# An eight-core encoder block: first input weights loaded by k-steps with the tokens, own squares on ScalarE, own sums on VectorE

## The chip, the cores and the metric

The kernel runs on all eight cores of one Trainium2 chip, in one launch and with no exchange between cores: each core computes its own tokens. The metric is the device time of the slowest core in microseconds, the median of the runs shown.

## What is computed

The reference is one encoder layer on two sequences (2048 and 1024 tokens of 1024 channels), in float32. Cut to what matters here:

```
def encoder_layer(x, norm1_g, w_in, w_fourier, w_pool, pool_scale, w_out, norm2_g, w_gate, w_up, w_down):
    h = rmsnorm(x, norm1_g)
    z = h @ w_in
    za = z[..., :A_WIDTH].reshape(b, s, A_HEADS, A_HEAD_DIM)      # 4 heads of 128: Fourier mixing
    zb = z[..., A_WIDTH:].reshape(b, s, B_GROUPS, B_GROUP_DIM)    # 4 groups of 128: centred pooling
    ya = fourier_mix(za, w_fourier).reshape(b, s, A_WIDTH)
    yb = pool_mix(zb, w_pool, pool_scale).reshape(b, s, B_WIDTH)
    x = x + jnp.concatenate([ya, yb], axis=-1) @ w_out
    h = rmsnorm(x, norm2_g)
    return x + (jax.nn.silu(h @ w_gate) * (h @ w_up)) @ w_down    # a final rmsnorm follows
```

## The kernel before, in words

**Tokens and tiles.** A core owns 384 tokens in six blocks of 64; with a halo for the pooling windows a block is 80 wide, all six 480 (WIDE). Channels lie on the 128 partitions, so x transposed is xt, eight k-steps of 128 x 480. A weight tile is 128 x 1024: eight 128 x 128 pieces, one for each k-step. Float32 products are made of rounded parts: ScalarE rounds a value to its high part (w_hi, xt_hi), VectorE subtracts to get the rest (w_lo, xt_lo), and TensorE adds three matmuls, high x high, high x low, low x high (`three`, lines 877 to 881).

**The head.** TensorE first runs WARM_UP (17) matmuls of ones (line 895), then the four pooling groups of w_in. Groups 0 to 2 (HALVED = 3) go k-step by k-step together, nine matmuls a k-step (lines 897 to 908; 396, 408 and 432 columns), then group 3 as a tile of its own, 24 matmuls of 480 columns (line 911, "tile 3" here). Loads are issued by SyncE's queue (SP) in the order of lines 371 to 381: first halves of w tiles 0 to 2 (columns 0 to 511, that is k-steps 0 to 3), second halves, and xt in five parts of 1, 1, 2, 2 and 2 k-steps (XT_PARTS), interleaved by hand. ScalarE (lines 562 to 576) and VectorE (lines 734 to 748) round and subtract in an order of their own, each piece behind its load.

**The own sum.** The pooling groups need rstd of the core's own tokens, own_rstd. The sum over channels of xt squared is made in two steps: k-step by k-step on the same partition into own_sum (128 x 480), then one matmul with ones over the partitions (line 915) into bank 4. Squares of k-steps 0 to 2 and most additions are on GpSimd (lines 419 to 434), squares of k-steps 3 to 7 on ScalarE (line 558, in place over xt_raw), one addition of two pairs on VectorE (line 754).

**The transform.** The Fourier heads are a transform of all tokens, 24 chunks of 128 tokens. For each chunk `dft(j)` (lines 918 to 932) issues eight matmuls, one for each k-step f, of the raw x chunk with a table of 130 columns, into bank f; three passes of eight chunks accumulate. Before this the table is scaled by the tokens' rstd: ScalarE squares each chunk with an accumulated sum (`square`) and takes roots for batches of two chunks, VectorE does `variance` and `scale_tables` (lines 698 to 715), so TensorE waits once every two chunks (tab_scaled). Banks 0 to 3 hold the pooling groups first, so chunk 0 waits for ScalarE's `stage_zb` (zb_staged) there, and bank 4 holds the own sum, so f = 4 waits for own_var (own_norm). FIRST_ORDER is the order of f in the first chunk of a pass.

**VectorE between batches.** After batch 0 VectorE makes own_var from bank 4 (line 760), after batches 1 to 4 a quarter of own_rstd each (lines 761 to 766). When the last quarter is there, GpSimd multiplies zb by own_rstd (line 477, four operations) and does the pooling windows.

**x chunks.** x_raw has 14 slots. The last three lie over xt_raw, so chunk 11's load waits until the own sum is done (line 391), and with it everything behind it on SP's queue; from chunk 14 on, a load waits for the chunk that used its slot (chunk_used).

Of the kernel before, what the change touches and what calls it, by code (L numbers as in the profile page):

```python
# [28 lines left out]
P = 128  # L29
# [63 lines left out]
FIRST_ORDER = (7, 0, 1, 2, 5, 6, 4, 3)  # L93
# [11 lines left out]
HALVED = 3  # L105
FIRST, SECOND = slice(0, D // 2), slice(D // 2, D)
# [6 lines left out]
STAGE_ZB_AFTER_CHUNK = {0: (0, 1), 1: (2,), 3: (3,)}  # L113
# [6 lines left out]
WARM_UP = 17  # L120
OWN_ON_GPSIMD, OWN_ADDED_ON_VECTOR = 3, 2
# [49 lines left out]
def encoder(nc, xt, xown, x, table, shares, gains, eye, chan, wf, wp, w_in, w_out, w_gate, w_up, w_down, out):  # L171
    with ExitStack() as ctx:
# [45 lines left out]
        own_sq, own_sum = (sb(f"own_{n}", [P, WIDE], at=window_at + 4 * WIDE * i) for i, n in enumerate(("sq", "sum")))  # L218
# [76 lines left out]
        def pool_gain(g):  # L295
# [17 lines left out]
        first_loaded = [sem(f"first_loaded{i}") for i in range(HALVED)]  # L313
        first_hi_done, first_ready = sem("first_hi_done"), sem("first_ready")
        eps_made = sem("eps_made")
        roots_warm, own_squared, own_pairs = sem("roots_warm"), sem("own_squared"), sem("own_pairs")
        ones_made, own_sq_chain, own_sum_made, own_norm = (
            sem("ones_made"), sem("own_sq_chain"), sem("own_sum_made"), sem("own_norm"))
# [32 lines left out]
        OWN_STEPS = 2 * OWN_ON_GPSIMD - 1 + OWN_ADDED_ON_VECTOR + 1  # L351

        with nc.Block() as block:
            @block.sync
            def _(sp):
# [9 lines left out]
                def load_first(i):  # L365
                    sp.dma_start(w_raw[i][:, FIRST], source(i)[:, FIRST]).then_inc(first_loaded[i], DMA)  # L366

                def load_second(i):
                    sp.dma_start(w_raw[i][:, SECOND], source(i)[:, SECOND]).then_inc(w_loaded[i], DMA)
# [12 lines left out]
                for j in range(CHUNKS):  # L382
# [7 lines left out]
                    if j == X_RAW - X_OVER_XT:  # L390
                        sp.wait_ge(own_sq_chain, OWN_STEPS)
# [25 lines left out]
            def _(pool):  # L417

                pool.wait_ge(xt_ready, KT - 2)
                for k in range(OWN_ON_GPSIMD):  # L420
                    into = own_sq if k else own_sum
                    if k:
                        pool.wait_ge(own_sq_chain, 2 * k - 1)
                    pool.tensor_tensor(into[:, :], xt_raw[:, k, :], xt_raw[:, k, :], ALU.mult).then_inc(own_sq_chain, 1)
                    if k:
                        pool.wait_ge(own_sq_chain, 2 * k)
                        pool.tensor_tensor(own_sum[:, :], own_sum[:, :], own_sq[:, :], ALU.add).then_inc(own_sq_chain, 1)
                for n, k in enumerate((KT - 1, OWN_ON_GPSIMD, OWN_ON_GPSIMD + 1)):
                    if k == KT - 1:
                        pool.wait_ge(own_squared, KT - OWN_ON_GPSIMD)  # L430
                    else:
                        pool.wait_ge(own_pairs, 1)
                    pool.wait_ge(own_sq_chain, 2 * OWN_ON_GPSIMD - 1 + n)
                    pool.tensor_tensor(own_sum[:, :], own_sum[:, :], xt_raw[:, k, :], ALU.add).then_inc(own_sq_chain, 1)
# [75 lines left out]
            def _(act):  # L510
# [56 lines left out]
                for k in range(1, 4):  # L567
                    round_xt(k)
# [107 lines left out]
            def _(dve):  # L676
# [62 lines left out]
                for k in range(1, 4):  # L739
                    rest_of_xt(k)  # L740
# [367 lines left out]
```

## Time and profile before

| | |
|---|---|
| median of 3 runs | 421.28 us (420.38 to 421.74) |
| the profiled execution, its time | 420.73 us |
| span of its slowest core (core 5) | 418.9 us |
| spans of the eight cores | 417.9 to 418.9 us |
| TensorE busy (matmul, weight load) | 97%, 96% of the span |
| VectorE, ScalarE, GpSimd busy | 54%, 43%, 22% |
| granted TensorE clock, means of the cores | 0.991 to 0.999 |
| moved by DMA | 62.97 MB, 150 GB/s over the span |

The page tells of one execution, on its slowest core. Times are microseconds from the start of the span. TensorE's matmuls overlap each other, so its busy time is not its work at peak; what counts is when it starts each piece and what it waited for. A float32 matmul without the three parts (the transform, the own sum) shows as two records. The granted clock is 1.00 at 2.4 GHz and 0.50 at 1.2 GHz.

### The profile page before, as it was taken

To read this page: it belongs to the slowest core of one execution; us is meant where nothing else is said; L and a number is where in the kernel's file an instruction comes from. 1 tells how busy PE (TensorE), PEld (TensorE's weight loads), DVE (VectorE), ACT (ScalarE), POOL (GpSimd) and SP (SyncE) were. 2 spreads that over 40 slices of the span, in tenths; PEclk is the share of its full clock that TensorE was granted. 3 is DMA by queue.
4 is the path that set the end of the run, shared out by engine and by line. 5 is a ranking of instruction groups with operands and counts; after the bars stand their busy time and mean duration, and the time that the engine had idled before them with its cause. 6 is when DMAs were issued, how large, how long until landed. Compare 5 with 4: busy or idle time off the path is not lost.

```text
span 418.9 us, 6109 instructions; the slowest of 8 cores (417.9 to 418.9 us)
## 1 busy us (share of the span) xinstructions
PE 407.6 (97%) x2466; PEld 400.9 (96%) x2466; DVE 224.3 (54%) x343; ACT 180.0 (43%) x269; POOL 93.3 (22%) x98
## 2 busy tenths in 40 slices
PE   7899999999999999999999999999999999999993
PEld 6689999999999999999999999999999999999992
DVE  3788877887498566545354545444543332333203
ACT  4688674945343244443434343434333333232401
POOL 0360698000298010100100110011000011101201
PEclk9999999999999999999999999999999999999999
DMA  7999999363064234543434342434343444342003
GB/s 178 305 317 325 322 330 324 128 201 101 18 186 152 100 101 152 152 137 115 143 109 147 105 150 101 151 101 152 92 135 107 133 138 132 103 132 86 2 0 150
DMA packets 19755, 62.97 MB, mean 150 GB/s; under 512 B 2320, under 2 KB 4496, under 8 KB 19600
## 3 DMA queue, kind: packets, MB, share of 16 engines
q1 hardware_dynamic: 19584, 62.58, 47.6%
q8 instruction: 19, 0.31, 0.3%
q14 instruction: 8, 0.07, 0.0%
q10 hardware_dynamic: 144, 0.01, 0.0%
HBM read 61.01 MB, written 1.57 MB: 149 GB/s over the span
## 4 chain that ended last, share of the span: by engine, by line
PE 93%; DMA 3%; DVE 1%; SPq 1%; ACT 1%; issue 0%; POOL 0%; POOLq 0%; ACTq 0%
PE bank L879 27%; PE bank L880 27%; PE bank L881 27%; PE bank L927 10%; DMA w_raw<-in_w_in 3%; DVE w_lo L729 1%; SPq L363 0%; PE bank L959 0%; PE bank L1042 0%; DVE w_lo L680 0%; DVE n_lo L831 0%; SPq L366 0%; PE bank L1031 0%; ACT w_hi L518 0%; POOL y_out L507 0%
## 5 line engine op out<-in xcount | busy, mean ns | idle before, releaser
L680 DVE TENSOR_TENSOR w_lo<-w_raw,w_hi 128x1024 fp32r<-128x1024 f32 (+1 forms) x81 | 99.9, 1235 | 128.8 <-ACT w_hi L518 128.8
L518 ACT ACTIVATE w_hi<-w_raw 128x1024 fp32r<-128x1024 f32 (+1 forms) x81 | 83.9, 1037 | 84.4 <-PE bank L881 83.3
L879 PE MATMUL bank<-n_hi,w_hi 128*128 128x384 f32 x352 | 118.0, 335 | 0.3 <-DVE n_lo L831 0.3
L881 PE MATMUL bank<-n_hi,w_lo 128*128 128x384 f32 x352 | 117.6, 334 | 0.0
L880 PE MATMUL bank<-n_lo,w_hi 128*128 128x384 f32 x352 | 117.6, 334 | 0.0
L879 PEld LDWEIGHTS bank<-n_hi,w_hi 128*128 128x128 f32 x352 | 66.1, 188 | 0.7 <-DVE n_lo L831 0.6
L880 PEld LDWEIGHTS bank<-n_lo,w_hi 128*128 128x128 f32 x352 | 66.1, 188 | 0.1
L881 PEld LDWEIGHTS bank<-n_hi,w_lo 128*128 128x128 f32 x352 | 66.1, 188 | 0.0
L881 PE MATMUL bank<-h_hi,w_lo 128*128 128x384 f32 x176 | 58.8, 334 | 0.0
L879 PE MATMUL bank<-h_hi,w_hi 128*128 128x384 f32 x176 | 58.8, 334 | 0.0
L880 PE MATMUL bank<-h_lo,w_hi 128*128 128x384 f32 x176 | 58.8, 334 | 0.0
L499 POOL TENSOR_TENSOR silu_r<-silu,rstd 128x384 f32<-128x384 f32 x22 | 22.3, 1012 | 158.4 <-ACT silu L653 158.4
L927 PEld LDWEIGHTS bank<-tab,x_raw 128*128 128x128 f32 x384 | 43.1, 191 | 0.6 <-issue 0.4
L927 PE MATMUL bank<-tab,x_raw 128*128 128x130 f32 x384 | 43.3, 275 | 0.0
L879 PEld LDWEIGHTS bank<-h_hi,w_hi 128*128 128x128 f32 x176 | 33.0, 188 | 0.0
L880 PEld LDWEIGHTS bank<-h_lo,w_hi 128*128 128x128 f32 x176 | 33.0, 188 | 0.0
L881 PEld LDWEIGHTS bank<-h_hi,w_lo 128*128 128x128 f32 x176 | 33.0, 188 | 0.0
L653 ACT ACTIVATE silu<-gate_in 128x384 f32<-128x384 f32 x22 | 11.6, 525 | 40.4 <-DVE gate_in L845 40.4
L486 POOL TENSOR_TENSOR sq<-res 128x384 f32<-128x384 f32 x13 | 15.7, 1207 | 59.2 <-DVE res L862 55.9
L656 ACT ACTIVATE h_hi<-prod 128x384 fp32r<-128x384 f32 x22 | 11.6, 526 | 38.7 <-DVE prod L851 38.7
L528 ACT ACTIVATE junk<-x_raw 128x1024 bf16<-128x1024 f32 x24 | 25.3, 1054 | 6.8 <-DMA x_raw<-in_x 6.0
L879 PE MATMUL bank<-y_hi,w_hi 128*128 128x384 f32 x64 | 21.4, 334 | 0.0
(138 smaller groups left out, 469.7 us busy)
## 6 DMA issues: line engine op xcount, KB each, us to landing
x_raw<-in_x SPq DMA_DIRECT2D x24, 512.0 KB, 15.6
w_raw<-in_w_gate SPq DMA_DIRECT2D x22, 512.0 KB, 4.0
w_raw<-in_w_up SPq DMA_DIRECT2D x22, 512.0 KB, 4.0
w_raw<-in_w_down SPq DMA_DIRECT2D x16, 512.0 KB, 3.9
w_raw<-in_w_out SPq DMA_DIRECT2D x8, 512.0 KB, 4.9
w_raw<-in_w_down SPq DMA_DIRECT2D x8, 384.0 KB, 3.3
w_raw<-in_w_in SPq DMA_DIRECT2D x5, 512.0 KB, 14.3
w_raw<-in_w_in SPq DMA_DIRECT2D x6, 256.0 KB, 8.1
```

The source lines that it names most:

```text
L486: pool.tensor_tensor((sq if d else sq_sum)[:, :], res[:, d, :], res[:, d, :], ALU.mult).then_inc(sq_chain, 1)
L499: pool.tensor_tensor(silu_r[f % 2][:, :], silu[f % 2][:, :], rstd[:, :], ALU.mult).then_inc(silu_scaled, 1)
L518: act.activation(w_hi[i % SPLIT][:, 0:n], w_raw[i % RAW][:, 0:n], ACT.Copy).then_inc(w_hi_done, 1)
L528: act.activation(junk[:, :], x_raw[j % X_RAW][:, :], ACT.Square, accum_out=sums[:, j:j + 1]).then_inc(squares_done, 1)
L653: act.activation(silu[f % 2][:, :], gate_in[f % 2][:, :], ACT.Silu).then_inc(silu_done, 1)
L656: act.activation(h_hi[:, f, :], prod[f % 2][:, :], ACT.Copy).then_inc(h_hi_done, 1)
L680: dve.tensor_tensor(w_lo[i % SPLIT][:, 0:n], w_raw[i % RAW][:, 0:n], w_hi[i % SPLIT][:, 0:n].bitcast(F32), ALU.subtract).then_inc(w_ready, 1)
L729: dve.tensor_tensor(w_lo[i][:, SECOND], w_raw[i][:, SECOND], w_hi[i][:, SECOND].bitcast(F32), ALU.subtract).then_inc(w_ready, 1)
L879: pe.matmul(into, hi, m_hi, start=first, stop=False)
L880: pe.matmul(into, hi, m_lo, start=False, stop=False)
L881: return pe.matmul(into, lo, m_hi, start=False, stop=last)
L927: mm = pe.matmul(spectrum(f)[:, :, r, :], x_raw[j % X_RAW][:, f * P:(f + 1) * P], tab[:, j, :].rearrange("p (a t) -> p a t", a=2), start=f ...
```

## The change

w_raw, w_hi and w_lo become one array each, so that three tiles can be loaded, rounded and subtracted by one instruction. The loads of w tiles 0 to 2 follow XT_PARTS: one DMA for all three tiles and the columns of 1, 1, 2, 2 and 2 k-steps, each followed by its part of xt. A row of such a DMA is 512 bytes (one k-step) or 1 KB (two) of a tile's 4 KB. ScalarE squares all eight own k-steps, four of them among the roundings; VectorE sums them in three instructions behind tile 3's remainder. The own sum's matmul comes behind chunk 0 without its f = 4, chunk 1 without its f = 4 follows, then f = 4 of both; the passes' other first chunks take f in order. zb of group 3 is staged a chunk earlier, and there are 14 warm-up matmuls.

```
-FIRST_ORDER = (7, 0, 1, 2, 5, 6, 4, 3)
+FIRST_ORDER = (7, 5, 6, 0, 1, 2, 3)
-STAGE_ZB_AFTER_CHUNK = {0: (0, 1), 1: (2,), 3: (3,)}
+STAGE_ZB_AFTER_CHUNK = {0: (0, 1), 1: (2,), 2: (3,)}
-WARM_UP = 17
+WARM_UP = 14
...
     # SyncE
-                load_first(0)
-                load_xt(0)
-                load_first(1)
-                load_first(2)
-                load_xt(1)
-                load_xt(2)
-                load_second(0)
-                load_xt(3)
-                load_second(1)
-                load_second(2)
-                load_xt(4)
+                def load_first(part):
+                    at = slice(P * XT_PARTS[part][0], P * XT_PARTS[part][1])
+                    tiles = w_in[HEADS:HEADS + TOGETHER, :, at].rearrange("g p c -> p g c")
+                    sp.dma_start(w_raws[:, 0:TOGETHER, at], tiles).then_inc(first_loaded[part], DMA)
+                for part in range(len(XT_PARTS)):
+                    load_first(part)
+                    load_xt(part)
...
                     if j == X_RAW - X_OVER_XT:
-                        sp.wait_ge(own_sq_chain, OWN_STEPS)
+                        sp.wait_ge(own_added, OWN_STEPS)
...
     # GpSimd: squares and sums of lines 419 to 434 are taken out
...
     # ScalarE
                 round_first(1)
+                round_xt(1)
                 round_first(2)
-                for k in range(1, 4):
-                    round_xt(k)
-                round_second(0)
+                round_xt(2)
+                round_xt(3)
+                square_own(0)
+                square_own(1)
+                round_first(3)
                 round_xt(4)
                 round_xt(5)
-                round_second(1)
-                round_second(2)
+                square_own(2)
+                square_own(3)
+                round_first(4)
                 round_xt(6)
                 round_xt(7)
                 round_w(GROUPS - 1)
-                for k in range(OWN_ON_GPSIMD, KT):
+                for k in range(4, KT):
                     square_own(k)
...
     # VectorE, behind rest_of_w(GROUPS - 1)
+                dve.wait_ge(own_squared, KT)
+                add_own(xt_raw[:, 0:4, :], xt_raw[:, 0:4, :], xt_raw[:, 4:8, :], 0)
+                add_own(xt_raw[:, 0:2, :], xt_raw[:, 0:2, :], xt_raw[:, 2:4, :], 1)
+                add_own(own_sum[:, :], xt_raw[:, 0, :], xt_raw[:, 1, :], 2)
...
     # TensorE, behind tile 3
-                pe.wait_ge(own_sq_chain, OWN_STEPS)
-                pe.matmul(bank[4][:, 0:WIDE], ones[:, :], own_sum[:, :], start=True, stop=True).then_inc(own_sum_made, 1)
-                for j in range(CHUNKS):
-                    dft(j)
+                dft(0, FIRST_ORDER)
+                pe.wait_ge(own_added, OWN_STEPS)
+                pe.matmul(bank[4][:, 0:WIDE], ones[:, :], own_sum[:, :], start=True, stop=True).then_inc(own_sum_made, 1)
+                dft(1, FIRST_ORDER)
+                dft(0, (4,)).then_inc(chunk_used, 1)
+                dft(1, (4,)).then_inc(chunk_used, 1)
+                for j in range(2, CHUNKS - 1):
+                    dft(j, range(KT)).then_inc(chunk_used, 1)
+                dft(CHUNKS - 1, range(KT))
```

## Rows read from the trace of the kernel before

**Rows 1.** The page's chain that ended last: share of the span by engine.

```profile
PE 93%; DMA 3%; DVE 1%; SPq 1%; ACT 1%; issue 0%; POOL 0%; POOLq 0%; ACTq 0%
```

**Rows 2.** The chain in order of time, core 5: start us, us, what.

```profile
4.73 11.73 DMA w_raw<-in_w_in
...
31.14 0.81 PE bank L915 x2
31.95 17.87 PE bank L927 x160
49.85 25.29 PE bank L927 x224
```

**Rows 3.** Groups by form, TensorE, 7.1 to 26 us: busy, mean ns, idle.

```profile
L879 PE MATMUL bank<-xt_hi,w_hi 128*128 128x396 f32 x8 | 3.1, 386 | 1.3 <-DVE xt_lo L685 1.3
L879 PE MATMUL bank<-xt_hi,w_hi 128*128 128x432 f32 x8 | 3.1, 386 | 1.4 <-DVE w_lo L725 0.9 <-DVE w_lo L729 0.5
L879 PE MATMUL bank<-xt_hi,w_hi 128*128 128x408 f32 x8 | 3.1, 383 | 0.9 <-DVE w_lo L729 0.7 <-DVE w_lo L725 0.2
```

**Rows 4.** Timeline of TensorE, core 5: start us, us, what, idle and releaser.

```profile
13.54 0.45 PE L879 MATMUL bank<-xt_hi,w_hi 128*128 128x396 f32 x1 [0.47 <-DVE xt_lo L685]
...
24.03 0.34 PE L879 MATMUL bank<-xt_hi,w_hi 128*128 128x396 f32 x1
...
25.75 0.38 PE L879 MATMUL bank<-xt_hi,w_hi 128*128 128x480 f32 x1
```

**Rows 5.** Timeline of ScalarE in the head, core 5.

```profile
9.59 0.70 ACT L522 ACTIVATE xt_hi<-xt_raw,gain 128x480 fp32r<-128x480 f32 x1 [0.43 <-DMA xt_raw<-in_xt]
12.04 1.28 ACT L522 ACTIVATE xt_hi<-xt_raw,gain 128x480 fp32r<-128x480 f32 x2 [1.76 <-DMA xt_raw<-in_xt]
...
19.93 1.06 ACT L518 ACTIVATE w_hi<-w_raw 128x1024 fp32r<-128x1024 f32 x1 [0.28 <-DMA w_raw<-in_w_in]
```

**Rows 6.** DMA view, the stretches 4 to 12 us and 12 to 18.4 us.

```profile
DMA packets 814, 1.75 MB, mean 219 GB/s; under 512 B 90, under 2 KB 279, under 8 KB 814
...
DMA packets 851, 2.16 MB, mean 338 GB/s; under 512 B 96, under 2 KB 202, under 8 KB 851
```

**Rows 7.** Timelines of ScalarE (first row) and VectorE: prices of squares and remainders.

```profile
20.90 2.57 ACT L558 ACTIVATE xt_raw<-xt_raw 128x480 f32<-128x480 f32 x5
...
4.59 0.69 DVE L725 TENSOR_TENSOR w_lo<-w_raw,w_hi 128x512 fp32r<-128x512 f32 x1 [3.55 <-ACT w_hi L550]
...
17.15 2.66 DVE L729 TENSOR_TENSOR w_lo<-w_raw,w_hi 128x512 fp32r<-128x512 f32 x2 [0.35 <-ACT w_hi L554]
...
87.02 1.22 DVE L680 TENSOR_TENSOR w_lo<-w_raw,w_hi 128x1024 fp32r<-128x1024 f32 x1
```

**Rows 8.** Timelines of VectorE and GpSimd (last row) between own sum and chunk 10.

```profile
31.99 0.66 DVE L760 TENSOR_SCALAR own_var<-bank 128x480 f32<-128x480 f32 x1 [1.72 <-PE bank L915]
32.56 0.16 DVE L702 TENSOR_SCALAR chunk_var<-sums 128x2 f32<-128x2 f32 x1
...
33.61 0.43 DVE L715 TENSOR_TENSOR tab<-tab,chunk_rstd 128x260 f32<-128x260 f32 x1
...
48.47 1.33 DVE L715 TENSOR_TENSOR tab<-tab,chunk_rstd 128x260 f32<-128x260 f32 x1
...
45.45 4.06 POOL L477 TENSOR_TENSOR zb<-zb,own_rstd 128x396 f32<-128x396 f32 x4 [15.73 <-DVE own_rstd L696]
```

**Rows 9.** Stretches, cores 6, then 5: busy by engine, PEclk, DMA, GB/s.

```profile
8.40:10.20 1.80, 0.21 (x3) 0.01 (x1) 0.75 (x2) 1.23 (x2) 0.00 (x0) 1.00 0.98 356
...
10.84:12.50 1.66, 1.66 (x7) 1.65 (x6) 1.01 (x2) 1.66 (x3) 0.00 (x0) 0.50 0.90 202
12.50:14.25 1.75, 1.75 (x7) 1.64 (x6) 0.94 (x2) 0.72 (x3) 0.00 (x0) 0.50 1.01 255
14.25:16.00 1.75, 1.75 (x11) 1.69 (x10) 1.68 (x3) 1.71 (x4) 0.24 (x1) 1.00 0.98 329
...
8.40:10.20 1.80, 0.93 (x4) 0.56 (x4) 0.69 (x1) 1.25 (x2) 0.00 (x0) 1.00 1.03 245
```

More of the change, by code:

```diff
@@ L188, in sb @@
             return nc.alloc_sbuf_tensor_at(name, shape, dt, offset=at)
-        w_raw = [sb(f"w_raw{i}", [P, D]) for i in range(RAW)]
-        w_hi = [sb(f"w_hi{i}", [P, D], F32R) for i in range(SPLIT)]
-        w_lo = [sb(f"w_lo{i}", [P, D], F32R) for i in range(SPLIT)]
+        w_raws = sb("w_raw", [P, RAW, D])
+        w_his = sb("w_hi", [P, SPLIT, D], F32R)
+        w_los = sb("w_lo", [P, SPLIT, D], F32R)
+        w_raw = [w_raws[:, i, :] for i in range(RAW)]
+        w_hi = [w_his[:, i, :] for i in range(SPLIT)]
+        w_lo = [w_los[:, i, :] for i in range(SPLIT)]
         res = sb("res", [P, KT, OWN])
@@ L217, in encoder @@
         window_at = mixing_at + 4 * GROUPS * WIDE
-        own_sq, own_sum = (sb(f"own_{n}", [P, WIDE], at=window_at + 4 * WIDE * i) for i, n in enumerate(("sq", "sum")))
+        own_sum = sb("own_sum", [P, WIDE], at=window_at)
         d_at = window_at + 8 * WIDE
@@ L417, in _ @@
             def _(pool):
[L419 to L434, printed above, removed]
                 chain = [0]
@@ L514, in round_w @@
                     n = tile_columns(i)
-                    act.wait_ge(w_loaded[i % RAW], DMA * (i // RAW + 1))
+                    act.wait_ge(w_loaded[i % RAW], DMA * (i // RAW + (i % RAW >= TOGETHER)))
                     if i >= SPLIT:
@@ L546, in round_spectrum, with round_first @@
                                    scale=g1(f)).then_inc(s_hi_done, 1)
-                def round_first(i):
-                    act.wait_ge(first_loaded[i], DMA)
-                    act.activation(w_hi[i][:, FIRST], w_raw[i][:, FIRST], ACT.Copy).then_inc(first_hi_done, 1)
-                def round_second(i):
-                    act.wait_ge(w_loaded[i], DMA)
-                    act.activation(w_hi[i][:, SECOND], w_raw[i][:, SECOND], ACT.Copy).then_inc(w_hi_done, 1)
+                def round_first(part):
+                    at = slice(P * XT_PARTS[part][0], P * XT_PARTS[part][1])
+                    act.wait_ge(first_loaded[part], DMA)
+                    rounded = act.activation(w_his[:, 0:TOGETHER, at], w_raws[:, 0:TOGETHER, at], ACT.Copy)
+                    if part < len(XT_PARTS) - 1:
+                        rounded.then_inc(first_hi_done, 1)
+                    else:
+                        rounded.then_inc(w_hi_done, TOGETHER)
                 def square_own(k):
@@ L737, in _ @@
                 rest_of_first(1)
+                rest_of_xt(1)
                 rest_of_first(2)
-                for k in range(1, 4):
-                    rest_of_xt(k)
-                rest_of_second(0)
+                rest_of_xt(2)
+                rest_of_xt(3)
+                rest_of_first(3)
                 rest_of_xt(4)
                 rest_of_xt(5)
-                rest_of_second(1)
-                rest_of_second(2)
+                rest_of_first(4)
                 rest_of_xt(6)
@@ L912, in _, with dft @@
                      lambda k: with_halo(xt_lo[:, k, :], GROUPS - 1), range(KT), True, True).then_inc(w_used, 1)
-                pe.wait_ge(own_sq_chain, OWN_STEPS)
-                pe.matmul(bank[4][:, 0:WIDE], ones[:, :], own_sum[:, :], start=True, stop=True).then_inc(own_sum_made, 1)
-                def dft(j):
+                def dft(j, fs):
                     r, first, last = j // PASS, j % PASS == 0, j % PASS == PASS - 1
                     pe.wait_ge(tab_scaled, j // BATCH + 1)
-                    for f in FIRST_ORDER if first else range(KT):
+                    for f in fs:
                         if j == 0:
```

59 lines of the change are left out of this document (28 added, 31 removed).

## The prediction

> **What bounds the kernel now.** The chain of waits comes first: TensorE holds 93% of the chain that ends last [rows 1], so the kernel can move only where TensorE stands still, and the diff touches nothing behind chunk 1 of the transform. Read in order of time, the chain has one transfer of 11.73 us at the head, the matmul of the own sum at 31.14, and a piece of 160 weight-load-and-matmul pairs (chunks 0 to 9, two pairs to a matmul, 17.87 / 80 = 0.223 us each) that breaks off at 49.85 [rows 2]. In the head, 7.1 to 26 us, the idle time of TensorE sums to 1.3 + 1.4 + 0.9 = 3.6 us, all ahead of the first matmul of a set of three and released by VectorE's remainders [rows 3]. TensorE's timeline then gives the pace: a k-step of three groups takes 25.75 - 24.03 = 1.72 us when nothing is late; tile 3 runs from 25.75 without a gap to the own sum's matmul at 31.14, 5.4 us for its 24 matmuls [rows 2, 4]. ScalarE's timeline says who is late: it starts each rounding of xt at the landing, 9.59, 12.04, then 19.93 for tile 3 [rows 5]. So the head is paced by transfers. They run at 219 GB/s from 4 to 12 us and at 338 GB/s from 12 to 18.4 us [rows 6].
>
> **The loads.** In the old order xt's third part is complete after 256 + 240 + 256 + 256 + 240 + 480 = 1728 KB, in the new one after 192 + 240 + 192 + 240 + 384 + 480 = 1728 KB: the same. xt's second part comes after 864 KB instead of 1248, at 219 GB/s some 1.8 us earlier. So k-steps 0 and 1 move forward, k-step 2 does not. With every transfer as quick per byte as now, k-step 1 would start at 9.59 - 1.8 + 1.5 = 9.3 (1.5 us is landing to first matmul, 12.04 to 13.54 [rows 4, 5]) and end at 11.0; k-step 2 would start at 13.54 again. From there TensorE no longer waits for second halves of weights.
>
> New are rows of 512 bytes (two parts) and 1 KB (three) in place of 2 KB: 1152 packets instead of 384 ahead of the end of xt's third part. No row shows such rows alone. Lower end: nothing. Upper end: if a packet cost the same whatever its length, 8 us x 16 / 814 = 157 ns [rows 6], 768 more on 16 engines would cost 7.5 us. I take 0.6 us, near the lower end, because the next stretch moved more packets a microsecond, and longer ones (851 in 6.4 us [rows 6]): their count isn't what sets the time. The Trainium skill's "DMA: Bandwidth & Descriptors" (Why small descriptors are slow) speaks against the change: a fixed overhead of some 3 bus cycles a packet. By that page 512 bytes would cost 19 cycles in place of 16.75: an estimate of 13% on 384 KB, 0.25 us, and a sum 0.35 us lower; no row here shows it.
>
> K-step 2 then starts at 14.1. Six k-steps take 10.3 us, and I add 0.3 us for k-steps 4 and 6, where ScalarE's two squares (0.51 us each, 2.57 / 5 [rows 7]) stand ahead of the rounding of weights. Tile 3 starts at 24.8 instead of 25.75: **1.0 us gained**. GpSimd is idle in the head now, so VectorE's remainders are not stretched: 128x512 took 0.69 us without it and 2.66 / 2 = 1.33 us beside it [rows 7]. This is inside the 1.0 us.
>
> **The clock.** Between the end of k-step 1 (11.0, or 11.4 with the small rows) and k-step 2 (14.1) TensorE stands still for some 2.7 us. Core 5 had nothing so long; core 6 came nearest: from 8.4 to 10.2 its TensorE was busy 0.21 of 1.80 us, and from 10.84 the granted clock was 0.50, 1.2 instead of 2.4 GHz, for both rows up to 14.25; then 1.00. Core 5, busy 0.93 us in the same 1.80, kept 1.00 [rows 9]. At half clock 7 matmuls went in 1.66 us, at full 11 in 1.75 [rows 9]. Lower end: nothing, the fall misses. Upper end: half of 14.25 - 10.84, 1.7 us. I take **1.5 us lost**, near the upper end, because with eight cores the slowest sets the time and the new wait is longer than core 6's; some of the fall lies inside the wait itself. Behind k-step 2 nothing absorbs it.
>
> **The own sum.** Eight squares on ScalarE (three more, 3 x 0.51), four of them in its waits for transfers; the GpSimd chain goes, VectorE gets three sums of 1920, 960 and 480 columns. From 0.69 us at 512 and 1.22 at 1024 [rows 7], about 1 ns a column plus 0.16: 2.2 + 1.2 + 0.7 = 4.1 us. Do they hide? Tile 3's weights land at 19.93 + 0.9; rounding 1.06, four squares 2.1, sums 4.1, then variance, root and scaling of the first tables, 1.5 us by batch 1 (32.56 to 33.61 + 0.43 [rows 8]): ready at 29.7. TensorE ends tile 3 at 31.14 - 1.0 = 30.1, or 31.6 with the clock. So they cost nothing, covered by tile 3, with 0.4 us of room; past that, each microsecond delays chunk 0 by one. The SyncE queue, which holds x chunk 11 and all loads behind it for the own sum, gets free earlier; no matmul waits for those loads, so no gain.
>
> The matmul of the own sum (0.81 us [rows 2]) moves behind seven matmuls of chunk 0, 7 x 0.223 = 1.56 us. TensorE loses nothing there. But VectorE's work behind it hangs on it: own_var at 31.99, then five batches of tables interleaved with four pieces of own_rstd, without a gap, to the tables of chunks 10 and 11, done at 48.47 + 1.33 = 49.80. TensorE starts chunk 10 at 49.85 [rows 2, 8]: this chain already sets the pace. Its last batch is stretched by GpSimd's four products from 45.45 [rows 8], which start when the last piece is ready and so move along with it. From the own sum's end to chunk 10 stay 17.9 us. TensorE now has only 9 + 64 matmuls, 16.3 us, to fill them: the work taken forward comes back as a wait of **1.56 us** ahead of chunk 10. The second chunk's bank 4 waits for own_var, 0.7 us after the matmul, covered by seven matmuls of chunk 1.
>
> Three fewer warm-up matmuls and the earlier staging of zb cost nothing: the first end before the first landing is rounded, the second is covered by six matmuls of chunk 0.
>
> **The sum,** against this execution (span 418.9, its time 420.73): -1.0 + 1.5 + 1.56 = +2.1 us. The runs' median is 421.28, 0.55 above it; I put the change on the median: **423.4 us**.
>
> **Rivals.** A measurement of this kernel tells 0.3%, 1.3 us, from no change: faster is below 420.0, slower above 422.5.
> - *The clock holds.* Core 5 kept it through its own, shorter waits [rows 9], and the new wait may pass like them. Then +0.6: 421.9, no difference. Against it: the wait is longer than the one that cost core 6 its clock.
> - *The transfers run at the later rate from the start* (faster). If the slow first stretch came from the order of the pieces, 1.75 MB at 338 instead of 219 GB/s bring all landings 2.8 us forward [rows 6]. K-step 2 starts at 10.7, tile 3 ends at 26.7, the tables are ready by then, no long wait, no fall: -4.4 + 1.56 = -2.8, 418.5. It decides once xt's third part lands before 10.8. Against it: xt and w came slowly in every kind of piece up to 12 us.
> - *Small rows cost more.* A third of the upper end is 2.5 us in place of 0.6: 425.3. Landings and squares move together, so no other cover helps.
> - *The move of the matmul isn't felt*: VectorE's chain gets shorter by what GpSimd no longer does beside it, and the wait ahead of chunk 10 stays away. Then +0.6, 421.9. Against it: GpSimd's work in the chain is the four products, which the diff doesn't touch.
>
> **Chances.** The forecast 0.42, small rows 0.16, clock holds 0.25, move not felt 0.05, transfers quicker 0.12. So slower 0.58, same 0.30, faster 0.12. The likeliest case alone reaches from 422.6 to 424.6 (0 to 1.2 us for the small rows, 1.2 to 1.7 for the clock). The range runs from 420.2, which leaves out most of the quick transfers, to 425.4, which leaves out half of the dear small rows.
>
> **What would show it.** Right: in TensorE's timeline a wait of 2.5 to 3.5 us ahead of k-step 2; on some cores a granted clock of 0.50 behind it; tile 3 starting near 24.8 on cores that keep the clock; own_var some 2.5 us after the end of tile 3; a wait of 1.5 us on VectorE's tables ahead of chunk 10. Wrong: ScalarE's third part of xt before 11 us, no wait ahead of chunk 10, or the sums of VectorE releasing chunk 0.

## The result, and the profile after

The changed kernel took **441.15 us** (median of 6 runs, 440.88 to 441.75), the kernel before in the same set 421.66 us (6 runs, 420.38 to 422.77): ratio 1.0474, 95% interval 1.0445 to 1.0502. Slower, and almost 16 us above the upper end of the forecast range.

In some executions of these programs two neighbouring cores go to a granted clock of 0.81, for some 160 us in every profile that holds it, which costs about 20 us; in this set that was so for 24 of the 32 pairs of cores in the changed kernel's 8 executions, in each of them for at least one pair. On chips 12, 0 and 6 the same kernel stood at 421.38, 421.52 and 421.98 us, 0.1 to 0.2% above the kernel before (below); which chip this first set ran on is not on record.

The cores view of the profiled execution shows the split at once; its columns are the span and the mean granted clock:

```profile
core 0: 418.9 us, clock 0.999
core 1: 418.6 us, clock 0.996
core 2: 438.7 us, clock 0.928
core 3: 438.7 us, clock 0.930
core 4: 439.1 us, clock 0.926
...
core 7: 438.3 us, clock 0.929
```

Cores 0 and 1 do the same work in 418.9 and 418.6 us, as the kernel before did in 417.9 to 418.9. The page of core 4 says when the others lose their time, and that TensorE holds the chain as before (the granted clock in tenths over 40 slices; shares of the chain that ended last, answering to [rows 1]):

```profile
PEclk9899988888888888888899999999999999999999
...
PE 92%; DVE 3%; DMA 2%; ACT 1%; issue 1%; SPq 0%; POOL 0%; POOLq 0%; DVEq 0%; ACTq 0%
```

Fifteen slices in a row show an 8. The stretches of core 4 fix the edges (busy us of PE, PEld, DVE, ACT, POOL, then the granted clock, the DMA share and GB/s):

```profile
8.00:10.84 2.84, 1.10 (x7) 0.72 (x6) 1.28 (x2) 1.22 (x3) 0.00 (x0) 1.00 1.05 292
10.84:14.25 3.41, 3.41 (x11) 2.83 (x10) 2.29 (x3) 2.46 (x5) 0.00 (x0) 0.50 0.93 284
14.25:18.00 3.75, 3.75 (x21) 3.65 (x20) 2.23 (x4) 3.75 (x7) 0.00 (x0) 1.00 1.02 347
...
49.00:54.80 5.80, 4.57 (x40) 4.57 (x41) 5.32 (x13) 4.58 (x11) 5.56 (x9) 1.00 1.01 327
54.80:80.00 25.20, 25.20 (x190) 25.20 (x189) 14.89 (x31) 11.82 (x22) 16.59 (x23) 0.81 0.88 290
80.00:150.00 70.00, 70.00 (x357) 68.67 (x356) 48.90 (x78) 31.83 (x54) 20.37 (x15) 0.81 0.35 106
150.00:214.80 64.80, 64.80 (x329) 64.46 (x329) 32.08 (x40) 22.52 (x30) 7.07 (x7) 0.81 0.33 106
214.80:300.00 85.20, 85.20 (x493) 85.20 (x493) 39.91 (x51) 32.57 (x41) 10.13 (x10) 1.00 0.41 127
```

And the same stretches of core 0, which kept its clock:

```profile
10.84:14.25 3.41, 1.79 (x10) 1.39 (x9) 2.06 (x3) 2.28 (x5) 0.00 (x0) 1.00 1.01 289
...
54.80:80.00 25.20, 25.20 (x209) 24.90 (x208) 18.66 (x38) 15.18 (x30) 16.34 (x23) 1.00 0.88 289
80.00:150.00 70.00, 69.72 (x403) 68.45 (x402) 51.30 (x79) 31.78 (x51) 21.71 (x16) 1.00 0.36 113
150.00:214.80 64.80, 64.80 (x376) 64.80 (x375) 34.39 (x45) 26.19 (x34) 8.14 (x8) 1.00 0.44 138
214.80:300.00 85.20, 85.20 (x493) 85.20 (x492) 39.84 (x51) 32.46 (x42) 11.12 (x11) 1.00 0.39 127
```

From 54.8 to 214.8 us core 4 records 190 + 357 + 329 = 876 matmuls, core 0 209 + 403 + 376 = 988. Compared matmul by matmul, core 4 starts the same one 0.4 us behind core 0 at the beginning of the stretch, 20.2 us behind at its end, and 20.2 us behind until the last: some 140 us of work took 160, 0.88 of the pace. Behind 214.8 us both record 493. The other five slow cores enter between 53.9 and 54.6 us and leave at 214.2 to 214.9. So the whole loss of 20 us lies in that one stretch.

What the prediction was about stands ahead of it. TensorE's timeline of core 4, answering to [rows 4] and to the last row of [rows 2]:

```profile
10.54 0.46 PE L866 MATMUL bank<-xt_hi,w_hi 128*128 128x396 f32 x1 [1.74 <-DVE xt_lo L664]
...
24.41 0.38 PE L866 MATMUL bank<-xt_hi,w_hi 128*128 128x480 f32 x1
...
50.23 5.00 PE L910 MATMUL bank<-tab,x_raw 128*128 128x130 f32 x42 [1.34 <-DVE tab L694]
```

The waits of the head now stand ahead of k-steps 0, 1 and 2 alone (here 0.93 us ahead of k-step 0 and 1.74 us ahead of k-step 1; on core 0 1.36, 0.28 and 1.62 us ahead of the three), tile 3 starts at 24.41 instead of 25.75 on the slowest core, and a new wait stands ahead of chunk 10. Over the eight cores tile 3 starts at 23.80 us in the mean (25.07 before), chunk 10 at 49.62 (49.17). ScalarE's timeline of core 4, answering to [rows 5], and the DMA view of its stretches 4 to 12 and 12 to 18.4 us, answering to [rows 6]:

```profile
9.03 0.69 ACT L496 ACTIVATE xt_hi<-xt_raw,gain 128x480 fp32r<-128x480 f32 x1 [0.96 <-DMA xt_raw<-in_xt]
...
12.19 1.28 ACT L496 ACTIVATE xt_hi<-xt_raw,gain 128x480 fp32r<-128x480 f32 x2 [0.95 <-DMA xt_raw<-in_xt]
...
19.18 1.04 ACT L492 ACTIVATE w_hi<-w_raw 128x1024 fp32r<-128x1024 f32 x1
20.13 2.07 ACT L533 ACTIVATE xt_raw<-xt_raw 128x480 f32<-128x480 f32 x4
```

```profile
DMA packets 1407, 1.78 MB, mean 222 GB/s; under 512 B 77, under 2 KB 1244, under 8 KB 1407
...
DMA packets 1022, 2.12 MB, mean 331 GB/s; under 512 B 79, under 2 KB 629, under 8 KB 1022
```

1407 packets took the place of 814 at the same 220 GB/s, and xt's third part is rounded from 12.19 us instead of 12.04. Last, VectorE's timeline around the wait and GpSimd's, answering to [rows 8]:

```profile
32.22 0.66 DVE L747 TENSOR_SCALAR own_var<-bank 128x480 f32<-128x480 f32 x1 [4.54 <-PE bank L918]
...
48.86 1.32 DVE L694 TENSOR_TENSOR tab<-tab,chunk_rstd 128x260 f32<-128x260 f32 x1
...
45.85 4.04 POOL L451 TENSOR_TENSOR zb<-zb,own_rstd 128x396 f32<-128x396 f32 x4 [45.43 <-DVE own_rstd L675]
```

From own_var to the tables of chunk 10 it is 50.18 - 32.22 = 17.96 us (49.80 - 31.99 = 17.81 before [rows 8]): the chain kept its length. It started later against TensorE: own_var begins 32.22 - 24.41 = 7.81 us behind the start of tile 3, before 31.99 - 25.75 = 6.24 us.

### The profile page after: what moved, and what is told of

The parts are those of the page before. It is cut to its first block, busy times and chain, and to the rows that moved or that the text cites. A ratio compares the mean times of both kernels' runs of the same rounds, so it can differ in the third digit from the quotient of the medians.

```text
span 439.1 us, 6097 instructions; the slowest of 8 cores (418.6 to 439.1 us)
## 1 busy us (share of the span) xinstructions
PE 427.6 (97%) x2460; PEld 421.8 (96%) x2460; DVE 221.4 (50%) x344; ACT 180.7 (41%) x271; POOL 81.9 (19%) x90
## 4 chain that ended last, share of the span: by engine, by line
PE 92%; DVE 3%; DMA 2%; ACT 1%; issue 1%; SPq 0%; POOL 0%; POOLq 0%; DVEq 0%; ACTq 0%
PE bank L866 28%; PE bank L867 28%; PE bank L868 28%; PE bank L910 7%; DMA xt_raw<-in_xt 2%; DVE tab L694 1%; DVE own_tmp L669 1%; ACT junk L502 1%; PE bank L948 0%; PE bank L1031 0%; DVE chunk_rstd L675 0%; DVE chunk_rstd L673 0%; DVE chunk_rstd L671 0%; PE bank L1020 0%; POOL y_out L481 0%
## 5 line engine op out<-in xcount | busy, mean ns | idle before, releaser
L866 PE MATMUL bank<-n_hi,w_hi 128*128 128x384 f32 x352 | 122.1, 347 | 0.0
L867 PE MATMUL bank<-n_lo,w_hi 128*128 128x384 f32 x352 | 121.6, 346 | 0.0
L868 PE MATMUL bank<-n_hi,w_lo 128*128 128x384 f32 x352 | 121.6, 345 | 0.0
L866 PEld LDWEIGHTS bank<-n_hi,w_hi 128*128 128x128 f32 x352 | 69.8, 198 | 0.3 <-issue 0.2
L867 PEld LDWEIGHTS bank<-n_lo,w_hi 128*128 128x128 f32 x352 | 69.8, 198 | 0.2 <-issue 0.2
L868 PEld LDWEIGHTS bank<-n_hi,w_lo 128*128 128x128 f32 x352 | 69.8, 198 | 0.0
L910 PEld LDWEIGHTS bank<-tab,x_raw 128*128 128x128 f32 x384 | 47.3, 206 | 2.3 <-DVE tab L694 1.9
L910 PE MATMUL bank<-tab,x_raw 128*128 128x130 f32 x384 | 47.7, 291 | 1.5 <-DVE tab L694 1.3
L635 ACT ACTIVATE h_hi<-prod 128x384 fp32r<-128x384 f32 x22 | 11.6, 526 | 38.7 <-DVE prod L838 38.7
L460 POOL TENSOR_TENSOR sq<-res 128x384 f32<-128x384 f32 x13 | 14.1, 1082 | 62.5 <-DVE res L849 55.9
L866 PE MATMUL bank<-y_hi,w_hi 128*128 128x384 f32 x64 | 23.6, 368 | 0.0
```

The source lines that it names most:

```text
L460: pool.tensor_tensor((sq if d else sq_sum)[:, :], res[:, d, :], res[:, d, :], ALU.mult).then_inc(sq_chain, 1)
L635: act.activation(h_hi[:, f, :], prod[f % 2][:, :], ACT.Copy).then_inc(h_hi_done, 1)
L866: pe.matmul(into, hi, m_hi, start=first, stop=False)
L867: pe.matmul(into, hi, m_lo, start=False, stop=False)
L868: return pe.matmul(into, lo, m_hi, start=False, stop=last)
L910: mm = pe.matmul(spectrum(f)[:, :, r, :], x_raw[j % X_RAW][:, f * P:(f + 1) * P], tab[:, j, :].rearrange("p (a t) -> p a t", a=2), start=f ...
```

## The experiments

Five sets of runs, each on one chip beside runs of the kernel before. "Pairs" below are pairs of cores (0/1, 2/3, 4/5, 6/7) whose mean clock was under 0.96, of all pairs in all executions. Most have the mean of 0.92 to 0.93 that the 160 us stretch at 0.81 gives. Seven executions took 455 to 476 us, three of them of the kernel before: in each both pairs of one die (cores 0 to 3 or 4 to 7) were under 0.96, the lower pair at 0.81 to 0.88, which is more than one stretch of 160 us. No profile of these seven was kept. A standstill is given from the start of one matmul to the start of the next; ahead of chunk 10 of the kernel before that is 0.30 us, counted as none. "End" is the mean span of the cores that kept their clock, which compares kernels without that stretch.

The theories: **A**, a standstill of TensorE ahead of chunk 10 followed by full load brings the 0.81; **B**, the new head does; **C**, the order of chunks 0 and 1; **D**, the lateness of VectorE's chain. Later: **E**, the chip's condition in that hour; **A2**, a standstill long enough for a fall to 0.50 keeps the 0.81 away; **F**, it matters what follows the standstill.

### First set, chip 15: the parts alone

Kernel before: 13 runs, median 422.72, pairs 7 of 52, end 418.30.

The changed kernel with the own sum's matmul ahead of chunk 0 again:

```
-                dft(0, FIRST_ORDER)
                 pe.wait_ge(own_added, OWN_STEPS)
                 pe.matmul(bank[4][:, 0:WIDE], ones[:, :], own_sum[:, :], ...)
+                dft(0, FIRST_ORDER)
```

> The changed kernel with the own sum's matmul put back ahead of chunk 0; all else as changed. Theory A (the wait that the move brings ahead of chunk 10, and TensorE's full load right behind it, take the granted clock to 0.81 for some 160 us): no wait ahead of chunk 10, no stretch at 0.81, all cores near 417.5 us of span, time 420 us, ratio to the kernel before 0.997. Theory B (the new head, its long wait ahead of k-step 2 and the unbroken run behind it, takes the clock down): still a stretch at 0.81 from about 54 us, 440 us, ratio 1.045.

Measured: 439.53 us (11 runs, 420.25 to 441.92), pairs 12 of 44, end 417.95; the standstill ahead of chunk 10 0.78 us. Without the runs at 0.81 the ratio is 0.9989 (0.9965 to 1.0013). The median is what B expected, the pairs are fewer than in the changed kernel's first set (24 of 32) and more than A's none.

The kernel before with the changed kernel's order on TensorE alone (chunk 0 without f = 4, own sum, chunk 1 without f = 4, then both f = 4; old head, old squares):

> The kernel before with the changed TensorE order alone: own sum's matmul behind seven matmuls of chunk 0, chunk 1 next, then f = 4 of both. Theory A: a wait of 1.5 us ahead of chunk 10 and behind it a stretch at 0.81 of 160 us, 443 us, ratio 1.05. Theory B: the wait of 1.5 us and no 0.81, 423.2 us, ratio 1.004.

Measured: 442.03 us (5 runs), ratio 1.0499 (1.0474 to 1.0524), pairs 9 of 20, end 419.74; standstill 1.45 us.

The changed kernel with GpSimd's four products held back, so that VectorE's last batch ahead of chunk 10 runs without them:

```
+                pool.wait_ge(tab_scaled, 6)
```

> The changed kernel, and GpSimd's four products of zb wait for the tables of chunks 10 and 11. VectorE's batch of these tables then isn't stretched (1.5 us in place of 4.5), so the wait ahead of chunk 10 goes, with the changed order of TensorE kept. Theory A: no 0.81, about 418 us of time, ratio 0.993. Theory B: 0.81 as in the changed kernel, 438 us, ratio 1.04. A third theory C (the order of chunks 0 and 1 itself): 438 us too.

Measured: 440.12 us (4 runs, 420.25 to 440.78), pairs 3 of 16, end 417.88; no standstill ahead of chunk 10 (one core stood 0.78 us ahead of chunk 12). This median too is B's or C's, not A's; again most pairs kept their clock.

The kernel before with a wait alone, in front of chunk 10, for GpSimd's second step of the pooling windows:

```
+                    if j == 10:
+                        pe.wait_ge(window_chain, 2)
```

> The kernel before, and TensorE waits ahead of chunk 10 for GpSimd's second step of the pooling window, at about 51.2 us in the profile of before, 1.4 us later than it starts chunk 10 now. Nothing else is changed. Theory A: a stretch at 0.81 of 160 us behind it, 443 us, ratio 1.05. Theories B and C: 423 us, ratio 1.003, clock 1.00.

Measured: 442.49 us (4 runs, 441.68 to 443.54), ratio 1.0517 (1.0486 to 1.0548), **pairs 16 of 16**; standstill 1.69 to 1.83 us on six cores. The stretches of its core 0:

```profile
48.50:60.40 11.90, 10.48 (x94) 10.32 (x93) 8.13 (x24) 8.80 (x18) 11.24 (x18) 1.00 0.99 328
60.40:80.00 19.60, 19.60 (x144) 19.60 (x144) 11.16 (x21) 9.56 (x19) 10.28 (x13) 0.81 0.83 278
...
150.00:220.50 70.50, 70.50 (x358) 70.16 (x357) 33.26 (x42) 24.83 (x32) 8.06 (x8) 0.81 0.35 112
220.50:400.00 179.50, 179.50 (x1037) 179.50 (x1036) 77.81 (x94) 63.89 (x79) 22.41 (x23) 1.00 0.41 124
```

The same 160 us at 0.81, from an edit of one wait. In this set the share grows with the standstill: 10 of 68 pairs with none (before and the third kernel), 12 of 44 at 0.78 us, 9 of 20 at 1.45, 16 of 16 at 1.8. Counted by executions with at least one such pair it is 6 of 13 for the kernel before, then 3 of 4 (the third kernel), 7 of 11, 5 of 5 and 4 of 4. B alone falls: the old head with the standstill has 9 of 20 and 16 of 16 pairs, the new head without it 3 of 16. That the head adds something is not excluded: the third kernel had a pair in three of its four executions. C falls as the only cause, since the last kernel keeps the old order.

Two things don't fit A as stated. Cores 6 and 7 of the last kernel were at 0.81 from 23.5 us on, ahead of chunk 10, so this pair's 0.81 is not the wait's doing; both had stood at 0.50 in the head. The stretches of core 6:

```profile
11.25:18.07 6.82, 5.49 (x16) 5.37 (x17) 4.46 (x7) 4.66 (x8) 0.69 (x1) 0.50 1.00 346
18.07:23.64 5.57, 5.57 (x30) 5.38 (x30) 5.57 (x5) 4.78 (x9) 5.26 (x5) 1.00 1.01 310
23.64:80.00 56.36, 56.36 (x388) 55.13 (x387) 40.22 (x93) 34.97 (x68) 30.74 (x38) 0.81 0.94 306
```

And the 0.81 began 4.3 to 5.1 us behind the start of chunk 10 on the six cores of the changed kernel, but 8.7 to 10.3 us behind it on the ten other cores of the second and the last kernel. No run explains the difference.

### Second set, chip 15 again: length and place

Kernel before: 23 runs, median 421.84, pairs 2 of 92, end 418.80.

The changed kernel with the standstill filled by seven matmuls into columns that nobody reads, behind chunk 9:

```
+                    if j == 9:
+                        for f in range(7):
+                            mm = pe.matmul(bank[f][:, 2 * SPEC:2 * SPEC + 120], x_raw[...], tab[:, j, 0:120],
+                                           start=False, stop=False)
```

> The changed kernel with seven matmuls more behind chunk 9, of chunk 9's own data into columns of the banks that nobody reads (120 columns each, some 1.5 us): TensorE works through the time in which it waited for the tables of chunk 10. Theory A (the standstill ahead of full load takes the clock down): most pairs of cores keep 1.00, as few at 0.81 as in the kernel before, and the cores that keep it end where those of the changed kernel do, 418.9 us. Theory D (the lateness of VectorE's chain, or the order of chunks 0 and 1, and not the standstill): three of four pairs at 0.81 as in the changed kernel, 441 us.

Measured: 422.47 us (12 runs), ratio 1.0007 (0.9990 to 1.0023), pairs 4 of 48, end 419.41.

The kernel before with a wait for GpSimd's first step of the pooling windows ahead of chunk 10 (`window_chain` 1):

> The kernel before, TensorE's wait ahead of chunk 10 made 0.7 us longer (GpSimd's first step of the pooling window in place of the second). Theory A with the length of the wait deciding: more pairs at 0.81 than in the kernel before and fewer than with 1.4 us more, where all eight cores had it; between 420.8 (no pair) and 442 us by execution. If any wait does: all, 442 us. Theory D: none more than before, 421.8 us.

Measured: 422.55 us (12 runs), ratio 1.0016 (1.0003 to 1.0028), pairs 3 of 48; standstill 1.08 us on most cores.

The same for a much later event (`d_made` 1):

> The kernel before, TensorE's wait ahead of chunk 10 made 3.4 us longer (until GpSimd's first group is done, 53.2 us). Theory A: all pairs at 0.81, 445 us. Theory D: clock 1.00, 425 us. A fall to 0.50 behind so long a wait would add up to 1.7 us.

Measured: 427.17 us (5 runs), ratio 1.0127 (1.0110 to 1.0143), pairs 1 of 20; standstill 3.8 us, and behind it 0.50 on all eight cores:

```profile
49.00:53.97 4.97, 1.44 (x14) 1.28 (x13) 4.40 (x13) 4.18 (x8) 4.72 (x8) 1.00 1.01 320
53.97:57.39 3.42, 3.42 (x19) 3.42 (x18) 1.95 (x7) 2.17 (x6) 3.25 (x7) 0.50 0.98 331
57.39:80.00 22.61, 22.61 (x202) 22.58 (x202) 11.88 (x23) 10.26 (x19) 13.22 (x17) 1.00 0.89 292
```

The kernel before with a standstill in the feed-forward stage (`pe.wait_ge(prod_done, f)` ahead of tile f = 10):

> The kernel before, and TensorE waits once in the gated layer, ahead of its tile for f = 10, until the product of f = 9 is done: a standstill of some 3 us near 225 us, all else as before. If the standstill alone does it, wherever it is: a stretch at 0.81 of 160 us behind it, 444 us. If it takes the transform's matmuls behind it (plain float32, a new weight every 130 columns): clock 1.00, 424 us.

Measured: 427.34 us (4 runs), ratio 1.0124 (1.0105 to 1.0143), pairs 1 of 16; standstill 3.3 us, 0.50 behind it on all eight cores.

"The longer, the likelier" finds no support here. But this set could not test A: it held neither the changed kernel nor the 1.8 us standstill, and the kernel before itself had 2 of 92 instead of 7 of 52 on this chip. That made E a theory of its own.

### Third set, chip 12: the changed kernel as its own control

Kernel before: 25 runs, median 421.13, pairs 0 of 100, end 418.36.

The changed kernel, no edit:

> The changed kernel itself once more, on the chip and in the hour of the next three, because the share of cores that fall to 0.81 also differs between the sets of runs of the kernel before (7 of 52 pairs of cores in the first set, 2 of 92 in the second). Theory A (the 1.6 us standstill ahead of chunk 10 brings the 0.81): more than half of the pairs of cores at 0.81, median near 441 us, while the kernel before beside it stays near 422. Theory E (the chip's own condition in that hour decides, not the kernel): as many pairs as the kernel before has in this set, and a median of 421.5 to 423 us if that is few.

Measured: **421.38 us** (10 runs, 420.79 to 423.61), ratio 1.0011 (0.9995 to 1.0027), pairs 0 of 40, end 418.97. The standstill is there, 1.62 to 1.65 us on every core, and the clock holds (TensorE's timeline and two stretches of core 0):

```profile
50.04 4.18 PE L910 MATMUL bank<-tab,x_raw 128*128 128x130 f32 x35 [1.38 <-DVE tab L694]
```

```profile
49.00:54.80 5.80, 4.76 (x42) 4.76 (x43) 5.32 (x13) 4.98 (x11) 5.55 (x9) 1.00 0.98 323
54.80:214.80 160.00, 159.72 (x985) 158.15 (x984) 104.36 (x159) 72.94 (x113) 46.42 (x47) 1.00 0.47 151
```

The filled standstill again (the edit of the second set):

> The changed kernel with seven short matmuls into unread columns behind chunk 9, so that TensorE does not stand still ahead of chunk 10, once more, beside the changed kernel in the same set. Theory A: few pairs of cores at 0.81 (not more than twice the share of the kernel before), median 421 to 423 us, with the same head, the same order and the same lateness of VectorE as the changed kernel. Theories B (the new head), C (the order of chunk 0 and the own sum's matmul) and D (VectorE's lateness): as many pairs as the changed kernel has, median near 441. Theory E: as many as everything else in this set.

Measured: 421.07 us (10 runs), ratio 1.0003 (0.9984 to 1.0021), pairs 0 of 40, end 418.84. It tells nothing on A, since the control had none either.

The kernel before with the wait in the middle of chunk 9:

```
+                        if j == 9 and f == KT // 2:
+                            pe.wait_ge(window_chain, 2)
```

> The kernel before with the wait for the second of GpSimd's products put into the middle of chunk 9: a standstill of about 2.7 us (1.8 measured for the same wait ahead of chunk 10, and half a chunk, 0.9 us, more). Theory A in its first form (the longer the standstill, the likelier the 0.81): all pairs at 0.81, median near 443 us. Theory A2 (a standstill that is long enough for the granted clock to fall to 0.50 ahead of the load keeps the 0.81 away, as with the 3.8 us wait, where the clock stood at 0.50 for 3.4 us on every core and 1 pair of 20 was at 0.81): cores that show 0.50 behind the standstill do not go to 0.81, cores that show 1.00 there do; between the two, a median of 424 to 427 us if the fall comes on all.

Measured: 424.84 us (4 runs), ratio 1.0069 (1.0047 to 1.0092), pairs 0 of 16; standstill 2.6 us, behind it 0.50 on cores 0, 3, 4 and 5, 1.00 on the other four, and none went to 0.81. A2 isn't decided by it.

The kernel before with the feed-forward standstill put behind three k-steps of the tile:

> The kernel before with a standstill of about 1.75 us in the middle of the feed-forward stage (the wait for VectorE's product put behind k-step 2 of a tile: 3.32 us measured for it at the tile's start, less three k-steps of 0.52 us). Theory A (a standstill of this length in full load brings the 0.81, wherever it is): most pairs at 0.81 from some 220 us on, median above 440 us. Theory F (what comes behind the standstill decides: the transform's matmuls do it, the feed-forward stage's split matmuls do not): as few pairs as the kernel before, median 1.6 to 2 us above it, 423 to 424.5 us.

Measured: 422.46 us (10 runs), ratio 1.0026 (1.0013 to 1.0040), pairs 2 of 40 (both in one run of 472.99 us); standstill 1.71 us, no fall to 0.50. It costs 1.6 us at the cores' end and says nothing for F or against it, as no kernel of this set was inclined to the 0.81.

### Fourth set, chip 0: control, filled, standstill alone, none

Kernel before: 20 runs, median 421.26, pairs 0 of 80, end 418.47.

The changed kernel:

> The changed kernel, as the control of this set. Theory A+E (the standstill brings the 0.81 on a chip inclined to it): on an inclined chip, which shows by the kernel before having some pairs at 0.81 or by the next but one kernel, more than half of the pairs at 0.81 and about 441 us; on a chip that is not, none and about 421.5 us. Theory E alone (the chip's condition, not the standstill): the same share as the kernel before in either case.

Measured: 421.52 us (11 runs), ratio 1.0008 (0.9992 to 1.0025), pairs 1 of 44, end 418.97. In the profiled execution core 4 was last, with 421.8 us, the others at 418.3 to 419.9. Its stretches:

```profile
11.39:14.80 3.41, 2.37 (x8) 1.71 (x7) 1.57 (x3) 1.56 (x3) 0.00 (x0) 0.50 1.01 295
14.80:18.22 3.42, 3.42 (x10) 3.32 (x11) 2.46 (x4) 3.42 (x7) 0.00 (x0) 0.50 1.00 344
18.22:27.00 8.78, 8.78 (x46) 8.50 (x46) 7.29 (x8) 7.12 (x14) 0.00 (x0) 1.00 1.00 332
```

This is the fall to 0.50 in the head that the prediction charged with 1.5 us. Here it lasted 6.8 us and cost 3: tile 3 starts at 26.83, on the other seven at 23.98 in the mean.

The filled standstill:

> The changed kernel with the standstill ahead of chunk 10 filled by seven matmuls into unread columns. Theory A+E: if the changed kernel of this set is mostly at 0.81, this one is not (share within twice that of the kernel before) and stands at 421 to 423 us. Theories B, C and D (head, order, lateness): the same share as the changed kernel. If the changed kernel has none here, this says nothing on them.

Measured: 421.22 us (10 runs), ratio 1.0009 (0.9993 to 1.0026), pairs 2 of 40 (one run of 476.03 us), end 418.93.

The kernel before with the 1.8 us standstill alone (16 of 16 pairs on chip 15):

> The kernel before with the 1.8 us standstill ahead of chunk 10 alone. Theory A+E: at least the share of pairs that the changed kernel has in this set; 442 us on an inclined chip, else 422.5 to 423.5 us (1.4 to 1.8 us of standstill added, of which the first 0.4 was there). Theory B (the new head): the share of the kernel before.

Measured: 422.86 us (5 runs), ratio 1.0042 (1.0027 to 1.0057), **pairs 0 of 20**, end 419.92; standstill 1.80 us on every core. So the standstill by itself costs 1.4 us and brings no 0.81 on this chip.

The changed kernel with both edits of the first set, the matmul ahead of chunk 0 and `pool.wait_ge(tab_scaled, 6)`:

> The changed kernel with the own sum's matmul ahead of chunk 0 again and GpSimd's products held back until six sets of table rows are scaled, so that VectorE's five products run without GpSimd beside them: no standstill over 0.6 us ahead of chunk 10. At full clock the cores end at 417 to 417.8 us, 0.5 to 1.2 less than in the kernel before, as with either edit alone (417.8 and 417.7): ratio 0.997 to 0.999. Theory A+E: its share of pairs at 0.81 is that of the kernel before. Theory B: that of the changed kernel.

Measured: 419.65 us (4 runs), ratio **0.9961 (0.9946 to 0.9976)**, pairs 0 of 16, end 417.12.

### Fifth set, chip 6: the changed kernel and the better one

Kernel before: 23 runs, median 421.16, pairs 3 of 92, end 418.30.

> The changed kernel. On a chip inclined to the 0.81: more than half of the pairs of cores there and about 441 us (Theory A+E). On another: none or few, 421.3 to 421.8 us, ratio 1.0005 to 1.0015, as in the two sets before.

Measured, the changed kernel: 421.98 us (12 runs), ratio 1.0019 (1.0004 to 1.0034), pairs 0 of 48, end 418.85.

> The changed kernel with the own sum's matmul ahead of chunk 0 and GpSimd's products held back: the same head, no standstill ahead of chunk 10. On a chip inclined to the 0.81, Theory A+E: the share of pairs of the kernel before; Theory B (the new head): that of the changed kernel. On another: 419.3 to 420.1 us, ratio 0.995 to 0.9975, as in the one set so far (0.9961); 0.998 or more would say that the gain was of that set alone.

Measured, the kernel with both edits: **419.49 us** (12 runs), ratio **0.9963 (0.9950 to 0.9976)**, pairs 3 of 48, end 416.99. It beats both kernels on both chips on which it ran. Timelines of TensorE, VectorE and GpSimd, core 0:

```profile
29.18 0.97 PE L918 MATMUL bank<-own_sum,ones 128*128 128x480 f32 x2
29.98 30.21 PE L911 MATMUL bank<-tab,x_raw 128*128 128x130 f32 x269
...
45.03 0.43 DVE L695 TENSOR_TENSOR tab<-tab,chunk_rstd 128x260 f32<-128x260 f32 x1
...
45.60 4.05 POOL L452 TENSOR_TENSOR zb<-zb,own_rstd 128x396 f32<-128x396 f32 x4 [45.17 <-DVE tab L695]
```

The tables of chunk 10 are done at 45.46, 0.43 us for the last instruction instead of 1.32, because GpSimd's products start behind it. TensorE runs from 29.98 to 60.19 without a gap. In the mean over the cores of the fifth set's profile, chunk 10 starts at 47.67 us, 1.5 us earlier than in the kernel before.

### What the sets decide

That the 0.81 is no fixed property of the changed kernel is shown: 24 of 32 pairs in the first runs, 0 of 40, 1 of 44 and 0 of 48 in the next three sets, with the same code and the same standstill. That the standstill alone can bring it on a chip inclined to it rests on one set of four executions: 16 of 16 pairs beside 7 of 52, from one added wait, less the one pair seen to fall ahead of the wait. That the same wait brought none on another chip is shown too (0 of 20). What fits all sets is A and E together, neither alone; it is argued from these sets, not shown on the changed kernel. Open: whether the changed kernel with its standstill filled would have stayed at 1.00 in the first set or on chip 15 in its first hour, because no inclined set held both; what made chip 15 inclined in one set and hardly in the next; whether the first result came from that chip; and D, which no set that had the 0.81 could separate from A in the changed kernel itself.

## Why the prediction was right or wrong, by its own steps

**The loads.** 1.0 us gained was forecast for tile 3; over the eight cores of the four profiles of the changed kernel its start lies at 23.80, 24.16, 24.33 and 23.58 us, 23.97 in the mean, 1.1 us ahead of 25.07. The size was right, the path only in part. By the bytes at one rate xt's second part was to come 1.8 us earlier; its rounding began at 8.85 us in the mean of the 32 cores, 0.9 us ahead of the 9.76 before, and k-step 1 started at 9.83 on core 0 and 10.54 on core 4, not at 9.3. So the one wait of 2.7 us ahead of k-step 2 became two, 1.2 us ahead of k-step 1 and 1.0 us ahead of k-step 2 in the mean. K-step 2 started at 13.38 in the mean (13.48 before); the gain lies behind it, 10.6 us to tile 3 instead of 11.6, where the waits for second halves are gone as forecast.

**The small rows.** 0.6 us were charged. 1407 packets ran at 222 GB/s where 814 had run at 219, and the third part of xt is rounded from 11.88 us in the mean of the 32 cores instead of 11.66 (11.55 to 12.12 by profile): 0.2 us, near the lower end and within what the profiles differ by. The Trainium skill's "DMA: Bandwidth & Descriptors" (Why small descriptors are slow) would have 13% on 384 KB, an estimate of 0.25 us; these rows are not fine enough to tell that from nothing.

**The clock in the head.** This step failed as a forecast of the likeliest case. The fall to 0.50 came on 2 of 32 cores in the four profiles (core 4 in both), not on the slowest core of nearly every run. The reason given for it failed as well, that the new wait would be longer than core 6's: no wait of 2.7 us came, and the length did not decide. Core 4's clock fell behind waits of 1.74 and 1.90 us, while core 2 of the fourth set's profile kept 1.00 behind one of 2.25 us. But the fall isn't idle: in the three later sets 9 of 32 runs of the changed kernel without the 0.81 took over 422.5 us, against 2 of 66 of the kernel before, and in each of the 9 the slowest core was the one with the lowest mean clock. So the fall is real, but the prediction took it as given where it happens in some runs. The one time that it was profiled on the last core without the 0.81 it cost 3 us rather than 1.5.

**The own sum's move.** Right in place and cause, and near in size. Forecast: a wait of 1.56 us on VectorE's tables ahead of chunk 10. Measured: 1.34 and 1.38 us idle on the cores shown, 1.61 to 1.66 from start to start on all 32 cores of the four profiles, and from tile 3 to chunk 10 25.8 us in place of 24.1 (means). The old head with this move alone ended 1.4 us later (419.74 against 418.30). That the own squares and sums are covered was right: chunk 0 starts without a gap.

**The sum.** Without the 0.81 the cores end 0.61, 0.50 and 0.55 us later than the kernel before in the three sets, and the medians lie 0.25, 0.26 and 0.82 us higher. This is the rival *the clock holds*, -1.0 + 1.56 = +0.6 at 421.9, not the forecast +2.1 at 423.4, which only the slowest runs came near (423.63 us for the profiled one of the fourth set, with a fall to 0.50). Two slips of the prediction change nothing here: its own terms let the likeliest case reach from 422.5 to 424.2, not from 422.6 to 424.6, and the diff does touch more behind chunk 1, the order of f in chunks 8 and 16, where no wait appeared.

**What was missing.** This is the step that put the first result outside the range: the clock's term priced only a fall to 0.50 in the head, 1.7 us at most, and took the rest of the kernel at 1.00. The sum had no term for a third level of the granted clock, since the trace of before shows 1.00 and 0.50 only [rows 9], and the rivals had none either. What the runs showed in its place is 160 us at 0.81, worth 20 us; what brings it stays open. The Trainium skill's "TensorE: Matmul & The Clock Gate" (Seeing it yourself) tells of a clock of 13/16 that takes a whole die once three of its cores run dense matmuls, and that stays while the load lasts. The value agrees: 0.81. The rest agrees in some executions at most: in the seven of 455 to 476 us both pairs of one die had it, once with means of 0.81 to 0.82 on all four cores, which is nearly the whole run. But the kernel before runs eight dense cores for 400 us mostly at 1.00, and in every profile that holds the 0.81 pairs of cores fell together and the stretch ended after some 160 us with the load going on.

## What to carry to other kernels

Follow the chain behind a moved instruction: TensorE lost nothing to the own sum's move, but the chain of 18 us that hangs on it did, and everything won in the head came back ten chunks later as a wait. The cure was found in the same rows: keep the move out, and hold back the off-path engine whose work stretches the last link (1.32 to 0.43 us), for 0.4% below the kernel before in both sets that ran it. Where a loss has no late row behind it, look at the cores view and the granted clock first, and run the same kernel again beside its control on another chip: a loss of 4.7% was one of 0.1 to 0.2% there.

## What the runs showed of the hardware that had not been expected

- In every profile that holds it the stretch at 0.81 has much the same length: 160.0 to 160.6 us on the six cores of the changed kernel, 160.0 to 161.6 us on the twelve cores that had it in the profiles of the first set, whether it began at 23 or at 60 us; and the two cores of a pair enter it some 0.2 us apart, each counted from its own start. The seven executions of 455 to 476 us, which have no profile, must have been at it longer, as their means show.
- At a granted clock of 0.81 TensorE kept 0.88 of its pace (140 us of work in 160 us).
- What a standstill behind full load, ahead of chunk 10 or in the feed-forward stage, did to the clock in the profiles, by its length: none of 0.78 to 1.8 us was followed by 0.50, of 2.6 us on 4 of 8 cores, of 3.3 and 3.8 us on 8 of 8.
- The same program had the 0.81 in 24 of 32 pairs in one set, on a chip that is not on record, and in 1 of 132 on three chips later.
